# A hybrid decoder layer on eight cores: four score banks in a ring, a stage barrier without GpSimd, and keys moved from the output projection to the up projection

**Trace summary.** How to read it: one execution, slowest core, us unless ns; L and a number is a source line. 1 busy time by engine, 2 the same in 40 slices (tenths; PEclk the granted TensorE clock), 3 DMA queues, 4 the chain that set the end, 5 groups by cost and what they waited for, 6 DMA issues and landing times.

```text
span 1298.2 us, 18835 instructions; the slowest of 8 cores (1283.3 to 1298.2 us)
## 1 busy us (share of the span) xinstructions
PE 993.5 (77%) x6204; PEld 515.5 (40%) x6248; DVE 831.2 (64%) x1229; ACT 579.6 (45%) x1196; POOL 365.0 (28%) x337
## 2 busy tenths in 40 slices
PE   2557987165551777776678778689999999999998
PEld 0224444132320443443444334345555555544443
DVE  2896788745842868787865886576766676623222
ACT  2335666553231777677774224344444444311111
POOL 4213344345631343334410025773002210000000
PEclk9779999567975786888889998899999999999999
DMA  9645665748368586777854687877227965122331
GB/s 189 177 163 162 205 209 201 128 71 147 98 162 172 157 228 180 191 191 201 203 180 159 222 189 226 201 183 138 56 51 133 160 115 98 52 95 99 114 114 50
DMA packets 63406, 196.97 MB, mean 152 GB/s; under 512 B 10656, under 2 KB 21664, under 8 KB 54608
## 3 DMA queue, kind: packets, MB, share of 16 engines
q0 software_dynamic: 29088, 132.13, 44.8%
q1 hardware_dynamic: 34224, 63.63, 14.6%
HBM read 231.17 MB, written 29.62 MB: 201 GB/s over the span
## 4 chain that ended last, share of the span: by engine, by line
PE 42%; DVE 20%; issue 13%; DMA 11%; POOL 6%; ACT 4%; SPq 2%; POOLq 2%; ACTq 0%; DVEq 0%; another core or an unknown queue 0%
PE opx L1868 12%; PE opx L1775 7%; PE optr L1780 5%; PE opx L1780 5%; DVE s_kt L140 4%; PE fpa L1775 4%; DVE l_sc L141 3%; DMA z_v<-cache_v,s_idx 3%; DMA l_vb<-cache_v,s_idx 2%; DMA kt_early<-cache_k,s_idx 2%; POOLq L73 2%; PE opx L1632 2%; ACT eE L1315 1%; PE psS L1255 1%; SPq L639 1%
## 5 line engine op out<-in xcount | busy, mean ns | idle before, releaser
L1315 ACT ACTIVATE eE<-psS 128x512 bf16<-128x512 f32 (+3 forms) x320 | 153.6, 534 | 39.0 <-PE psS L1261 23.3
L1868 PE MATMUL opx<-wdb,mT 128*128 128x512 bf16 (+1 forms) x733 | 160.7, 379 | 2.6 <-DVE cbuf L1824 1.9
L1255 PE MATMUL psS<-qkT 64*128 64x512 bf16 (+3 forms) x320 | 67.9, 415 | 77.2 <-ACT eE L1315 59.6
L1775 PE MATMUL opx<-hn2T,wup 128*128 128x412 bf16 (+1 forms) x584 | 118.0, 345 | 0.0
L1273 PE MATMUL psO<-vA,eE 128*128 128x129 bf16 x1088 | 111.1, 251 | 0.9 <-ACT eE L1315 0.2
L1794 ACT ACTIVATE cbuf<-opx,f_cvb,f_cvw 128x410 f32<-128x410 f32 (+1 forms) x73 | 50.6, 693 | 135.6 <-PE opx L1775 133.9
L1868 PEld LDWEIGHTS opx<-wdb,mT 128*128 128x128 bf16 (+1 forms) x748 | 72.5, 97 | 90.8 <-issue 2.5
L1273 PEld LDWEIGHTS psO<-vA,eE 128*128 128x128 bf16 x1088 | 80.1, 112 | 35.1 <-issue 34.6
L1780 PE MATMUL opx<-hn2T,wup 128*128 128x410 bf16 (+1 forms) x448 | 87.5, 338 | 0.0
L1780 PE MATMUL optr<-hn2T,wup 128*128 128x410 bf16 (+1 forms) x432 | 86.5, 343 | 0.0
L115 POOL DMA_INDIRECT s_kt<-cache_k,s_idx x36 | 46.2, 1283 | 136.7 <-DVE l_sc L141 131.9
(11 more groups left out here) (325 smaller groups left out, 1925.7 us busy)
## 6 DMA issues: line engine op xcount, KB each, us to landing
wup<-w_up POOLq DMA_DIRECT2D x36, 512.0 KB, 8.2
xt<-xp SPq DMA_DIRECT2D x16, 512.0 KB, 6.1
oxt<-xp SPq DMA_DIRECT2D x16, 512.0 KB, 5.6
xscr<-oxt SPq DMA_DIRECT2D x16, 512.0 KB, 7.5
dxt<-xscr SPq DMA_DIRECT2D x16, 512.0 KB, 3.3
o_yp<-dxt SPq DMA_DIRECT2D x16, 512.0 KB, 2.6
wdb<-w_down POOLq DMA_DIRECT2D x22, 256.0 KB, 8.1
winb<-w_in POOLq DMA_DIRECT2D x4, 1024.0 KB, 13.3
```

The source lines that it names most:

```text
L1255: a = pe.matmul(psS[(2 * m + c) % 3][:, qlo:512], lhsT=kT[64 * c:64 * c + 64, h, kb * 128:(kb + 1) * 128], rhs=qT[64 * c:64 * c + 64, h, Q ...
L1315: act.activation(out=eE[i % 4][:, qlo:512], in_=psS[i % 3][:, qlo:512], func=AF.Exp, scale=0.125)._wait_ge(s_qk, i + 1).then_inc(s_ex, 1)
L1775: m = pe.matmul(pa[x % 3][:, :nb + 2], lhsT=wup[0][WBUF[sn]][:, kc, k * 128:(k + 1) * 128], rhs=hn2T[:, kc, c0:c0 + nb + 2], start=(kc == ...
L1868: m = pe.matmul(px[i % 2][:n, hf, :], lhsT=mT[:, fc, c0:c0 + n], rhs=wdb[:, fc, hf * 512:(hf + 1) * 512], start=(fc == 0), stop=(fc == NFC ...
```

**Starting point.**

| | us |
| --- | --- |
| median of 3 runs | 1308.79 |
| the three runs | 1302.75, 1308.79, 1328.04 |
| the profiled execution | 1299.86 |
| its span, slowest core | 1298.2 |
| spans of the 8 cores | 1283.3 to 1298.2 |

**Reference program.**

```
proj = rmsnorm(x) @ w_in                      # q | k | v | u, 512 columns each
o    = softmax(q1 k1') v - lam * softmax(q2 k2') v      # 4 heads, two score maps per head, causal
z    = glu(gelu(ssm(u)))                      # complex diagonal state space model
x    = x + concat(rmsnorm(o), z) @ w_o
a, g = rmsnorm(x) @ w_up                      # 2 x 2816 columns
x    = x + (silu(causal_conv3(a)) * g) @ w_down
y    = rmsnorm(x)
```

**Change tried.**

- The barrier after the state space stage counts four engines; POOL waits for it but does not drain and does not count.
- The mask `negm` is loaded and computed at the start of the program instead of the start of the attention. ACT's two small exponentials move from ahead of the scores to steps 3 and 5, and the end of the first sample from step 0 to step 6.
- Scores use four banks. The turns, sums and picks have no bank of their own any more: all uses of PE go around one ring of four (`USES`), and each waits until the use four before it has been read. The turn of the last group goes to a bank of `psO`.
- Of the fourth sample's keys, 2 (T = 48, 49) stay in the output projection, after tiles 4 and 9, and 14 (T = 50 to 63) are in the up projection. Its values start at step 11 instead of 3 and end at 44 instead of 34; what follows them starts at step 45 instead of 35.
- The last block is left out for 8 slabs instead of 7, so 8 slabs are loaded twice.

```diff
-    def stage_end(self):
-
-        self.n_bar += 1
-        for e in (self.pe, self.dve, self.act, self.pool, self.sp):
+    def stage_end(self, with_pool=True):
+
+        enders = [self.pe, self.dve, self.act, self.sp] + ([self.pool] if with_pool else [])
+        self.n_bar += len(enders)
+        for e in enders:
             e.drain().then_inc(self.bar, 1)
         for e in (self.pe, self.dve, self.act, self.pool, self.sp):
-            e.wait_ge(self.bar, 5 * self.n_bar)
+            e.wait_ge(self.bar, self.n_bar)
...
         pe_all(), dve_all(), act_all(), pool_all()
-        g.stage_end()
+        g.stage_end(with_pool=False)
...
-    K_WO = {48: 1, 49: 4, 50: 7, 51: 10, 52: 13}
-    K_UP = {T: 2 + 5 * (T - 53) // 2 for T in range(53, 64)}
-    X_UP = {1: (48, 53), 10: (53, 57), 20: (57, 61), 28: (61, 64)}
-    V_UP = dict(zip(range(48, 64), (3, 5, 7, 9, 11, 13, 15, 17, 19, 22, 24, 26, 28, 30, 32, 34)))
-    C0 = 35
-    SLABS_A = 7
+    K_WO = {48: 4, 49: 9}
+    K_UP = {T: 3 + 5 * (T - 50) // 2 for T in range(50, 64)}
+    X_UP = {9: (48, 52), 19: (52, 56), 29: (56, 60), 37: (60, 64)}
+    V_UP = dict(zip(range(48, 64), (11, 13, 15, 17, 21, 23, 25, 27, 30, 32, 34, 36, 38, 40, 42, 44)))
+    C0 = 45
+    SLABS_A = 8
...
-        psS = [g.ps("psS%d" % j, [128, 512], F32, st_) for j in range(3)]
+        psS = [g.ps("psS%d" % j, [128, 512], F32, st_) for j in range(4)]
...
-        END_AT = [0] + [X_AT[16 * s_ + 14] + 1 for s_ in (1, 2)]
+        END_AT = [6] + [X_AT[16 * s_ + 14] + 1 for s_ in (1, 2)]
...
+        USES = [("qk", 0, 0), ("qk", 0, 1)]
+        for m in range(len(STEPS)):
+            if m + 1 < len(STEPS):
+                USES += [("qk", m + 1, 0), ("qk", m + 1, 1)]
+            USES += [("sum", s_, 0) for s_ in ends(m, 1)] + [("pick", s_, 0) for s_ in ends(m, 3)]
+            if m - 8 in last_m:
+                USES.append(("turn", last_m.index(m - 8), 0))
+        bank = {u: psS[k % 4] for k, u in enumerate(USES)}
+        read_by = {"qk": lambda m, c: (s_ex, 2 * m + c + 1), "turn": lambda x, _: (s_mx, x + 1), "sum": lambda s_, _: (s_rz, s_ + 1), "pick": lambda s_, _: (s_acc, s_ + 1)}
+
+        def pe_bank(*use):
+
+            k = USES.index(use)
+            if k >= 4:
+                kind, a, c = USES[k - 4]
+                pe.wait_ge(*read_by[kind](a, c))
+            return bank[use]
...
-            if m:
-                pe.wait_ge(s_ex, max(2 * m - 1, 1))
             for c in range(2):
-                a = pe.matmul(psS[(2 * m + c) % 3][:, qlo:512], lhsT=kT[64 * c:64 * c + 64, h, kb * 128:(kb + 1) * 128],
+                a = pe.matmul(pe_bank("qk", m, c)[:, qlo:512], lhsT=kT[64 * c:64 * c + 64, h, kb * 128:(kb + 1) * 128],
...
+                if m == 3:
+                    act_lambda()
+                elif m == 5:
+                    act_self()
                 act_samples(m)
...
         def pool_mix():
-            late.gather_k(52)
-            pool.wait_ge(g.k_red, 52)
+            pool.wait_ge(g.k_red, 48)
+            pool.wait_ge(s_x, 10)
             pool_slab(0), pool_slab(1)
-            late.gather_k(53)
             pool.wait_ge(s_px, 16)
-            for T in (54, 55, 56):
+            for T in (50, 51, 52):
                 late.gather_k(T)
...
+        g.negm, g.s_negm, s_tri = g.sb("negm", [128, 128], BF16), g.sem("c_negm"), g.sem("c_tri")
+        g.pool.dma_start(out=g.negm[:], in_=g.trimask).then_inc(s_tri, 16)
+        g.dve.tensor_scalar(out=g.negm[:], in0=g.negm[:], scalar1=-1.0, scalar2=1e30, op0=ALU.add, op1=ALU.mult)._wait_ge(s_tri, 16).then_inc(g.s_negm, 1)
```

More of the change, by code:

```diff
@@ L1190, in dve_samples @@
                 dve.wait_ge(od.h, od.n)
-                dve.reciprocal(out=zz[:, 1, :], in_=pz[:, 0:8]).then_inc(s_rz, 1)
+                dve.reciprocal(out=zz[:, 1, :], in_=bank["sum", s_, 0][:, 0:8]).then_inc(s_rz, 1)
                 od.up(dve.tensor_tensor(out=zz[:, 2, :], in0=zz[:, 1, :], in1=zz[:, 4, :], op=ALU.mult)._wait_ge(s_rz, s_ + 1))
@@ L1235, in pe_samples @@
             for s_ in ends(m, 1):
-                pe_mix_bank("sums")
+                b_ = pe_bank("sum", s_, 0)
                 pe.wait_ge(s_z, s_ + 1)
-                pe.matmul(pz[:, 0:8], lhsT=g.ones_f[:, :], rhs=zz[:, 0, :], start=True, stop=True).then_inc(s_pz, 1)
+                pe.matmul(b_[:, 0:8], lhsT=g.ones_f[:, :], rhs=zz[:, 0, :], start=True, stop=True).then_inc(s_pz, 1)
             for s_ in ends(m, 3):
-                pe_mix_bank("picks")
+                b_ = pe_bank("pick", s_, 0)
                 pe.wait_ge(s_va, s_ + 1)
@@ L1243, in pe_samples @@
                 for h in range(4):
-                    a = pe.matmul(pmx[0:NSC, h * 128:(h + 1) * 128], lhsT=pick[:, s_, h, :], rhs=vall[:, h * 128:(h + 1) * 128], start=True, stop=True)
+                    a = pe.matmul(b_[0:NSC, h * 128:(h + 1) * 128], lhsT=pick[:, s_, h, :], rhs=vall[:, h * 128:(h + 1) * 128], start=True, stop=True)
                 a.then_inc(s_pk, 1)
@@ L1260, in pe_qk @@
                 for c in range(2):
-                    pe.matmul(psS[(2 * m + c) % 3][:, qlo:qlo + 128], lhsT=idb[:, :], rhs=negm[:, :], start=False, stop=True).then_inc(s_qk, 1)
+                    pe.matmul(bank["qk", m, c][:, qlo:qlo + 128], lhsT=idb[:, :], rhs=negm[:, :], start=False, stop=True).then_inc(s_qk, 1)
         def pe_av(m):
@@ L1293, in pe_turn @@
             pe.wait_ge(s_ob, x + 1)
-            pe_mix_bank("turns")
+            if x == 15:
+                pe.wait_ge(s_osb, 48)
+                b_ = psO.bitcast(BF16)[:, 2, 0:512]
+            else:
+                b_ = pe_bank("turn", x, 0).bitcast(BF16)[:, 0:512]
             for qt in range(4):
-                t = pe.transpose(out=ptp[:, n * qt:n * qt + n], in_=src[:, qt, :], identity=idb[:n, :n])
+                t = pe.transpose(out=b_[:, n * qt:n * qt + n], in_=src[:, qt, :], identity=idb[:n, :n])
             t.then_inc(s_tp, 1)
@@ L1341, in act_store @@
             h, QB = x // 4, x % 4
-            act.activation(out=mixT[:, h, QB * 512:QB * 512 + 512], in_=ptp[:, :], func=AF.Copy)._wait_ge(s_tp, x + 1).then_inc(s_mx, 1)
+            act.activation(out=mixT[:, h, QB * 512:QB * 512 + 512], in_=psO.bitcast(BF16)[:, 2, 0:512] if x == 15 else bank["turn", x, 0].bitcast(BF16)[:, 0:512], func=AF.Copy)._wait_ge(s_tp, x + 1).then_inc(s_mx, 1)
         def pool_root(x, n):
```

54 lines of the change are left out of this document (21 added, 33 removed).

**Estimate beforehand.** Waits between engines were taken to bound the attention and output projection, PE the up projection. Gains 9.3 + 14 + 15.2 + 2 = 40.5 us, from a mean of 1303.8, gave 1263 us; own range 1252 to 1275, wide range 1243 to 1287.

**Outcome.** The kernel now needs 1.7% less time.

The changed kernel takes 1282.6 us (median of 4 runs, 1281.6 to 1284.3) against 1307.4 of the kernel before in the same session. The ratio is 0.983, with a 95% interval of 0.981 to 0.985: some 22 us faster, where 40.5 were forecast. 1263 was predicted, so the time lies 20 us above the number: outside the forecast's own range, 1252 to 1275, and inside the wide one, 1243 to 1287, that takes in most of the rivals. The gain is 1.7%, just under the 2% that were taken as telling and that the prediction had given a chance of 0.81. The slowest core of its profiled execution is core 3, with a span of 1280.3 us.

What follows compares the result with a forecast made beforehand.

Steps and rivals of the forecast that it cites:

- the rivals: Whole kernel: ring frees everything (1244, chance 0.17), DVE paces attention (1278, 0.18), barrier fails (1271, 0.08), slower (1334, 0.04).
- the 2%: Whole time: smallest difference told from no change; below 1282.6 us counts as faster, chance 0.81.
- Output projection: Output projection: three keys moved out gain 15.2 us (9 to 16), leaving 78 to 82 us with two stalls of 3.4.
- Up projection: Up projection: added keys and later values gain 2 us, between 8 lost and 10 gained; waits for values 8 to 20.
- better places for the gathers of values: Up projection: values begin later and leave four or five steps instead of three at several collisions; 2 us gained.
- the exclusive lock: Up projection: POOL's multiplies and DVE operations with two SBUF inputs exclude each other; taken as 0, up to 13.6 us lost.
- The ring: Attention: a fourth score bank removes ACT's waits for scores; gain 14 us (0 to 35).
- the second rival: Attention: DVE paces it, so the ring gives nothing; 26 us gained in all, 1278 us, chance 0.18.
- half of ACT's 18.6 us behind the mask matmul: Attention's diagonal steps: half of these waits for scores go with four banks, 9 us of the ring's 14.
- The start: Start of the attention: without POOL in the barrier, DVE's first key comes 9.3 us earlier (2 to 18).
- the load of m8: Start of the attention: this parameter load sets DVE's first key; issued at about 390.9, it lands after 11.9 us, at 402.8.
- The other rule: Attention: PE's small pauses where PSUM banks are cycled swing its clock; whether a fourth bank calms it was left open.

Runs made afterwards that it cites:

- e6: The changed kernel with the fourth sample's keys and the slabs placed as before; ratio 0.9967 to the kernel before.
- light keys: DVE's multiplies of keys 16 to 47 left out: 1284.8 us in the kernel before, 1243.6 us in the changed one.
- e1: The kernel before with the ring of four banks alone; ratio 0.9939 to the kernel before.
- the five kernels named under e8: Those without POOL in the barrier and with early w_o loads: e2, the changed kernel, e5, e6, and the changed kernel with POOL's root earlier (ratio 0.967).
- e8: The changed kernel with the w_o loads issued only once the parameters and the broadcast query are in; ratio 0.977 to the kernel before.
- e2: The kernel before with POOL out of the barrier's count alone; ratio 0.9972 to the kernel before.
- e9: The kernel before with POOL's root ahead of the step's gathers, and scale, turn and store one step later; 1292.7 us, ratio 0.989.
- e5: The changed kernel with the mask loaded and computed in the attention as before; 1275.1 us in its one comparable run.
- e10: The changed kernel with POOL's root earlier, scale, turn and store a step later, and w_o loads late; ratio 0.9668 to the kernel before.
- e4: The changed kernel without DVE's multiplies of keys 16 to 47; 1243.6 us.
- e3: The kernel before without DVE's multiplies of keys 16 to 47; 1284.8 us.
- e11: The kernel before without DVE's multiplies of keys 16 to 47, timed again; 1279.7 to 1288.1 us.
- e12: The changed kernel without DVE's multiplies of keys 16 to 47, timed again; 1243.9 and 1255.0 us.

**Why the prediction was right or wrong.**

**Output projection: right.** 15.2 forecast, 14.8 measured, in 82.0 us with two stalls of 3.42. In the kernels with full keys it takes 95.1 to 95.4 us with the keys as before and 80.6 to 81.0 with them moved, whatever else is changed.

**Up projection: right within its bounds, the gain hardly shown.** 2 forecast, 3.8 measured in this pair; the mean is 343.3 us, on core 3 the waits for values 18.2 (8 to 20 were said) and 1.4 us of waits for slabs. But single profiles differ as much: 342.7 to 348.3 us in the seven with keys and slabs as before (345.4 in the mean), 341.8 to 345.4 in the seven with them moved (343.2). The forecast reason, better places for the gathers of values, is not borne out: as a mean over the cores TensorE waits 17.2 us for them before, 14.1 after, and 14.7 in e6, which has the old places. POOL's 14 multiplies take 4.53 us each and DVE's tap 0.645, as in the earlier trace rows, so they don't slow each other. By the exclusive lock that the prediction weighed from the Trainium skill ("SBUF — State Buffer", "SBUF: two separate sides") up to 13.6 us would have been lost if it reached these taps. They read one input from PSUM, and nothing was lost.

**The ring: the step that failed is the choice of 14.** The mechanism is there: with light keys some 10 us come between the fourth and the last key, and 2.4 behind it. But the prediction took 14 "as the middle" between 0 and 35, because "each side waits for the other in turn". DVE's own rows bound it better: of its idle time only the 14.6 us of waits for ACT's copies, and what it waits behind its last key, are within reach of a bank, while the 205.1 busy and the 26.4 for the root are not. To take 14 in full was to take nearly all of the first. It shrank by 2.1 as a mean over the cores. The upper bound of 35 (by its own terms 274 less 240, which is 34) left this wait out of DVE's list. Measured are 1.5 us in the middle and 2.7 behind the last key, where DVE has no key left; alone (e1) 8, with 3 more ahead of the fourth key. This is the second rival, DVE paces the attention (1278, chance 0.18): its mechanism came, at a price of 4.2 instead of 0.

The term was also mis-sized ahead of that. It let half of ACT's 18.6 us behind the mask matmul go and a third of the other 13.5. On the slowest cores these are 17.9 and 6.7 after: the diagonal steps, from which 9 of the 14 were to come, gave almost nothing.

**The start: right in kind, mis-sized.** 9.3 forecast at an unchanged landing time; 5.2 measured at the first key, 4.5 at the fourth (4.5 to 7.7 at the first key over the four kernels with this start). The prediction took 11.9 us for the load of m8, "as the load competes with the same w_o as before". It competes with more: the barrier had also kept SP's loads until POOL's gathers had landed. Before, on core 6, the DMA engines are busy 0.82 of 394 to 396 us and 0.04 of 396 to 399, up to the barrier, and move 121 GB/s from 400 to 412; after, on core 3, 256 GB/s from 392 to 404. Without POOL the loads are asked for 8 us earlier, and in the five kernels named under e8 they take 1 to 5 us longer. The prediction had also named the load of m8 as last, while here the broadcast query lands later still (2.32 us of wait). e8 shows that w_o's loads make up part of the delay; that the gathers make the rest fits the landing times, but no run took them away. The 5.2 us lie between the 9.3 taken and the bound of 2.2 for a load behind the gathers and all of w_o.

**Ahead of the fourth key the ring's gain is lost again.** From the first key to the fourth it takes 27.0 to 27.3 us before and in e2 and e9, 25.3 with the ring alone, and 27.7 to 28.1 in all six kernels that have ring, barrier and order of the start changed, and full keys (after, e5 to e8, e10). So the ring's 2 us are gone there, and half a microsecond more. With all three changed ACT and TensorE run ahead, stand for lambda, then 12 us for the first sample's sum, and restart slowly. In the stretch 32 to 39 us behind the gate, after, core 3, against 30 to 38 us in e1, core 3:

```profile
423.00:430.00 7.00, 4.78 (x32) 2.66 (x33) 4.78 (x8) 5.05 (x17) 0.79 (x1) 0.50 0.74 258
```

```profile
407.00:415.00 8.00, 6.28 (x60) 3.42 (x59) 5.88 (x9) 6.90 (x20) 2.16 (x2) 0.92 0.52 168
```

The granted clock is 0.50, the lower of TensorE's two levels, after TensorE did nothing from 412 to 424 us, and 0.92 in e1. As a mean over the cores, from the first key to the fourth, it is 0.63 to 0.66 in the six, 0.70 to 0.71 before and in e2 and e9, and 0.74 in e1, so the low clock goes along with the loss. The six also share the first sample's end at step 6 instead of 0, which puts its operations on DVE behind the second key. Which of the two takes the 2 us was not tried.

**Before the attention** the profiled execution lost 5.5 us that the forecast did not have; by the profiles of e5's comparison some 2.4 of them go with the kernel, from a cause that is not known.

The sum of what is measured in this pair of profiles: 4.5 at the start, 1.5 and 2.7 for the ring, 14.8 and 3.8 are 27.3; less 5.5 this is 21.8, and the eight cores' mean span fell by 21.6. That the time still lies in the wide range is owed to the width that the second rival gave it, not to the terms.

**What to carry to other kernels.**

When an engine has fixed work spread through a stage, write down its list for that stage: busy time, and each wait with the engine that it waits for. A faster partner is worth at most what it can take off that list, however long the partner's own waits are. Then take the fixed work away in a run: if the partner's change pays only there, the fixed work was hiding it. Short work that such an engine waits for belongs ahead of long issues on the helper's queue (here 13 to 15 us, together with taking the result a step later). And a barrier that opens earlier starts transfers into traffic that it used to let drain, so take their landing time from a place with that traffic.

**What the runs showed of the hardware.**

POOL's small operations are slower beside DVE's multiply. In 423 to 606 us of the changed kernel, core 3, the root and the issue of a key's gather (min, median, max in ns):

```profile
L1356 POOL TENSOR_TENSOR l_ss<-l_ss x11: 1036/1048/3011, 430.2 to 605.1; 128x4 f32<-128x4 f32 x11
...
L116 POOL DMA_INDIRECT s_kt<-cache_k,s_idx x22: 937/1005/3345, 431.5 to 604.1; - x22
```

and in e4, where those multiplies are left out:

```profile
L1360 POOL TENSOR_TENSOR l_ss<-l_ss x13: 1007/1042/1052, 424.0 to 594.3; 128x4 f32<-128x4 f32 x13
...
L116 POOL DMA_INDIRECT s_kt<-cache_k,s_idx x27: 936/948/1152, 423.0 to 593.3; - x27
```

A root of 3.01 us began at 489.14, 0.18 behind a multiply of DVE's (488.96 to 491.24), and ended 0.9 us after it, about its own length alone. Over all cores, 420 to 680 us, the 18 roots that start during such a multiply take 2.32 to 3.01 us and the other 102 take 1.01 to 1.07; in the kernel before 16 take 2.98 to 3.01 and 104 take 1.03 to 1.07. The longest gather issue falls from 3.35 to 1.15 us, and POOL's busy time for the same work from 83.6 to 65.6 us. The prediction had looked at this rule in the up projection alone. The Trainium skill, "SBUF — State Buffer", section "SBUF: two separate sides", says that a DVE operation with two SBUF inputs and a GpSimd operation that reads SBUF take their shared ports in turn, each for its whole length; the roots agree with it. DVE's multiplies show nothing of it: those that start while a POOL instruction runs take 2.27 to 2.29 us, like the others.

The other rule weighed in the prediction, of the Trainium skill's "TensorE: Matmul & The Clock Gate", section "A second HAM failure mode: psum-queue depth-cycling", says that TensorE's short pauses between groups of matmuls, where PSUM banks are cycled, make the clock swing. A fourth bank did not calm it here: the granted clock is 0.81 as a mean over the cores from 46 to 260 us behind the gate before, 0.80 after, 0.81 in e1. With light keys it is 0.87 and 0.88 with three banks (e3, e11), 0.89 and 0.90 with four (e4, e12).
